# Layer 0's attention placed ahead of the sample selection, with the selection and the search in pieces between its pairs

## What was changed

The change has four parts. `select(4)` is split into six stages (`select_rows(0)` to `(5)`), and it and the 12 search steps no longer run in `values_in`; a new function `beside_pairs` runs one stage and one search step after each of the first six pairs, and four search steps after each later pair. The selection writes into a new buffer `chosen`, placed in the area of masks, in place of a view of `tg`, which the attention uses. The scores of the sample's new keys are copied into `new_scores` at pair 2 and masked at pair 15, where the selection's result is there. The copies of the sample's queries for the keys go from 12 to 8 instructions, with three tiles in each.

```diff
--- before.py
+++ after.py
@@ -185,6 +185,7 @@
         e8, selm, offb = small[0:8, 0:64], small[0:64, 64:72], small[0:32, 232:256]
         sign, need_at, reached, passed = (seek[:, i:i + 1] for i in range(4))
         ramp, onehot = scs[:, 0:16], scs[:, 16:48]
+        new_scores = seek[:, 0:NSAMP]
         passed_out = tg[:, :, :].rearrange("p a t -> p (a t)")[:, 0:PAST + 1]
         prefix, digit, candidate = (bits[:, i:i + 1] for i in range(3))
 
@@ -195,6 +196,7 @@
         a_v = placed("a_v", [P, NBLK, 256], F32, VALUES_AT)
         a_vs = placed("a_vs", [8, 256], F32, VALUES_AT + 3584)
         a_maskb = placed("a_maskb", [P, 1152], F32, VALUES_AT + 1280)
+        chosen = placed("chosen", [P, PAST + 1], F32, VALUES_AT + 1280 + 256)
         a_sc = placed("a_sc", [P, 1152], F32, VALUES_AT + 2432)
 
         b_tiles = a_tiles[:14]
@@ -343,7 +345,7 @@
 
         SHIFTS = [27, 23, 19, 15, 11, 7, 3, 0]
         SEEK_TILE, SEEK_COL = 7, 300
-        Q_PLACED = {"idx": 16, "mem_a": 20, "a": 32, "mem_b": 36, "b": 48}
+        Q_PLACED = {"idx": 16, "mem_a": 20, "a": 28, "mem_b": 32, "b": 44}
         V_MOVED = 16 * 2 * NBLK * 4
         Q_ZEROED = {"a": 1, "idx": 2, "mem_a": 3, "b": 4, "mem_b": 5}
 
@@ -1512,10 +1514,6 @@
                 for i, (g, tb) in enumerate(M["v_units"]):
                     if tb == 4 and M["chunk"] + M["ntiles"] // 2 + g + 2 < M["out_chunk"]:
                         split(M["chunk"] + M["ntiles"] // 2 + g + 2)
-                if M["layer"] == 0:
-                    select(4)
-                    search_steps(12)
-
             def spread(buf, parts, at, step):
                 return buf[parts, at:at + (NSAMP - 1) * step + 1:step]
 
@@ -1531,12 +1529,14 @@
                 dve.wait_ge(q_zeroed, Q_ZEROED[k])
                 lo, hi = slice(0, 64), slice(64, P)
                 if kind == "a":
-                    for t, (ha, hb) in enumerate(PAIRS_A):
-                        for parts, h in ((lo, ha), (hi, hb)):
-                            at = 256 * (t // 3)
-                            to = qa[parts, at:at + 256].rearrange("p (g x) -> p g x", x=64)[:, :, h:h + 49:48]
-                            dve.tensor_copy(to, a_tiles[6 + t][parts, SEQ:T].rearrange("p (g h) -> p g h", h=2))\
-                               .then_inc(q_placed, 1)
+                    for p in range(2):
+                        for parts, h in ((lo, PAIRS_A[3 * p][0]), (hi, PAIRS_A[3 * p][1])):
+                            by_sample = qa[parts, 256 * p:256 * p + 256].rearrange("p (g x) -> p g x", x=64)
+                            for odd in range(2):
+                                at = h + 48 * odd
+                                dve.tensor_copy(by_sample[:, :, at:at + 3],
+                                                tiles[parts, 6 + 3 * p:9 + 3 * p, SEQ + odd:T:2].rearrange("p t g -> p g t"))\
+                                   .then_inc(q_placed, 1)
                 else:
                     to = qmem if kind == "mem" else qblk
                     for t in range(2 if kind == "mem" else 6):
@@ -1624,12 +1624,14 @@
 
                 if k == 1:
                     dve.wait_ge(r_used, items_of("mem", "key", 0)[-1]["r"] + 1)
-                    chain(dve.tensor_tensor_reduce(arow[:, PAST:COLS_A], psf[:, 1024:1024 + NSAMP], scs[:, PAST:COLS_A],
-                                                   -SCALE, -NEG, ALU.add, ALU.min, rs[:, 1:2]))
+                    chain(dve.tensor_copy(new_scores, psf[:, 1024:1024 + NSAMP]))
                     dve.tensor_scalar(mrow[:, :], psf[:, 1536:1536 + MEM], -SCALE, -TAKEN, ALU.mult, ALU.min,
                                       accum_out=rs[:, 2:3]).then_inc(rows_masked, 1)
                 elif k == 14:
                     dve.wait_ge(r_used, items_of("a", "key", 0)[-1]["r"] + 1)
+                    dve.wait_ge(sample_masked, 1)
+                    chain(dve.tensor_tensor_reduce(arow[:, PAST:COLS_A], new_scores, scs[:, PAST:COLS_A], -SCALE, -NEG, ALU.add,
+                                                   ALU.min, rs[:, 1:2]))
                     chain(dve.tensor_tensor_reduce(arow[:, 0:PAST], psf[:, 1024:2048], scs[:, 0:PAST], -SCALE, -NEG, ALU.add,
                                                    ALU.min, rs[:, 4:5]))
                     settle()
@@ -1723,7 +1725,7 @@
                     cols = slice(SC0[which], SC0[which] + (which + 1) * P)
                     return (a_sc[:, cols], tkw[:, 0:(which + 1) * P], a_maskb[:, cols], TOPK_PROMPT,
                             tk[:, which, :])
-                return (scs[:, 0:PAST + 1], work[:, 0:PAST + 1], passed_out, TOPK_SAMPLE, tk[:, 0, :])
+                return (scs[:, 0:PAST + 1], work[:, 0:PAST + 1], chosen[:, :], TOPK_SAMPLE, tk[:, 0, :])
 
             def seek_tables():
 
@@ -1807,29 +1809,40 @@
 
                 sc, wk, out, k, found = search_operands(which)
                 settle()
-                if which < 4:
-
-                    dve.tensor_scalar(out, wk, TAKEN, NEG, ALU.is_gt, ALU.mult).then_inc(mask_ready, 1)
-                    return
+                dve.tensor_scalar(out, wk, TAKEN, NEG, ALU.is_gt, ALU.mult).then_inc(mask_ready, 1)
+
+            def select_rows(stage):
+
+                sc, wk, out, k, found = search_operands(4)
                 least, count, need = found[:, 7:8], found[:, 8:9], found[:, 9:10]
-                chain(dve.tensor_scalar(out, sc, least, 0.0, ALU.is_gt, ALU.add, accum_out=count))
                 settle()
-                chain(dve.tensor_scalar(need, count, -1.0, float(k), ALU.mult, ALU.add))
-                chain(dve.tensor_scalar(sc, sc, least, None, ALU.is_equal))
-                settle()
-                chain(dve.tensor_tensor_scan(wk, sc, sc, 0.0, ALU.add, ALU.max))
-                settle()
-                chain(dve.scalar_tensor_tensor(wk, wk, need, sc, ALU.is_le, ALU.mult))
-                settle()
-                chain(dve.tensor_tensor(out, out, wk, ALU.add))
-                settle()
-                chain(dve.tensor_scalar(sc, out, -1.0, -NEG, ALU.add, ALU.mult))
-
-                settle()
-                chain(dve.tensor_copy(found[:, 0:1], scs[:, PAST:PAST + 1]))
-                settle()
-                dve.tensor_scalar(scs[:, PAST:COLS_A], offp[:, :], found[:, 0:1], None, ALU.add)\
-                   .then_inc(sample_masked, 1)
+                if stage == 0:
+                    chain(dve.tensor_scalar(out, sc, least, 0.0, ALU.is_gt, ALU.add, accum_out=count))
+                elif stage == 1:
+                    chain(dve.tensor_scalar(need, count, -1.0, float(k), ALU.mult, ALU.add))
+                    chain(dve.tensor_scalar(sc, sc, least, None, ALU.is_equal))
+                elif stage == 2:
+                    chain(dve.tensor_tensor_scan(wk, sc, sc, 0.0, ALU.add, ALU.max))
+                elif stage == 3:
+                    chain(dve.scalar_tensor_tensor(wk, wk, need, sc, ALU.is_le, ALU.mult))
+                elif stage == 4:
+                    chain(dve.tensor_tensor(out, out, wk, ALU.add))
+                else:
+                    chain(dve.tensor_scalar(sc, out, -1.0, -NEG, ALU.add, ALU.mult))
+
+                    settle()
+                    chain(dve.tensor_copy(found[:, 0:1], scs[:, PAST:PAST + 1]))
+                    settle()
+                    dve.tensor_scalar(scs[:, PAST:COLS_A], offp[:, :], found[:, 0:1], None, ALU.add)\
+                       .then_inc(sample_masked, 1)
+
+            def beside_pairs(k):
+
+                if k < 6:
+                    select_rows(k)
+                    search_steps(1)
+                else:
+                    search_steps(4)
 
             searched = [0]
 
@@ -1921,7 +1934,7 @@
             tiles_in(A, 6, 16)
             values_in(A)
             place_rows(A, ("mem_a", "a"))
-            attend(pairs[0], lambda k: search_steps(4), rows_step, rows_store)
+            attend(pairs[0], beside_pairs, rows_step, rows_store)
             outputs_rest(A)
             split(A["out_chunk"] + 1)
             tiles_out(A)
```

## The program it belongs to

```python
def mixer_a_prompt(p):
    ...
    def block(t0):
        ...
        sc = indexer_scores(sl(iq), ik, sl(iw), t0 + jnp.arange(Q_BLOCK), pos)
        vals, idx = lax.top_k(sc, n_sel)                       # n_sel = 128
        return gqa_sparse_attend(sl(q), take(kv, idx), jnp.isfinite(vals))
...
def mixer_a_sample(p, kv_pool, kidx_pool, page_table):
    ...
    ik_past = kidx_pool[page_table].reshape(b, PAST_LEN, IDX_DIM)
    ik_all = jnp.concatenate([ik_past, ik], axis=1)            # 1025 keys
    sc = indexer_scores(iq, ik_all, iw, pos, jnp.arange(n_len))
    vals, idx = lax.top_k(sc, n_sel)                           # n_sel = 256
    ...
    o = gqa_sparse_attend(q, kv_sel, jnp.isfinite(vals))
    return o, mq, kv, ik
```

## The kernel as it stood

| | |
|---|---|
| time, median of 3 runs | 2177.58 us (2177.47 to 2182.6) |
| profiled execution, its own time | 2180.17 us |
| span in the profile | 2178.2 us |
| busy: TensorE (PE) / weight loads / VectorE (DVE) / ScalarE (ACT) / GpSimd (POOL) | 96% / 92% / 45% / 33% / 16% |
| mean granted TensorE clock | 0.984 |
| values of layer 0 on TensorE | 572.4 to 586.9 us |
| attention of layer 0 on TensorE | 587.4 to about 715 us |

### Its profile

How to read it: one execution, slowest core, us unless ns; L and a number is a source line. 1 busy time by engine, 2 the same in 40 slices (tenths; PEclk the granted TensorE clock), 3 DMA queues, 4 the chain that set the end, 5 groups by cost and what they waited for, 6 DMA issues and landing times.

```text
span 2178.2 us, 43064 instructions
## 1 busy us (share of the span) xinstructions
PE 2089.2 (96%) x17509; PEld 1996.6 (92%) x17509; DVE 979.4 (45%) x1340; ACT 708.2 (33%) x917; POOL 345.4 (16%) x301
## 2 busy tenths in 40 slices
PE   6999999989889999999999999999998999999997
PEld 6999999987745899999999999999996689999997
DVE  7333333568874443333354333335532353333344
ACT  5332122421256333322243332224223552322232
POOL 2010011132333210001111100011421130100111
PEclk9999999999999999999999999999999999999998
DMA  5324422321455132332244224225236122223212
GB/s 211 134 82 145 165 88 99 128 70 44 157 181 156 59 140 96 131 131 92 75 143 155 96 97 140 102 75 196 87 104 228 46 78 97 77 87 108 97 60 76
DMA packets 60067, 246.57 MB, mean 113 GB/s; under 512 B 8642, under 2 KB 30538, under 8 KB 42930
## 3 DMA queue, kind: packets, MB, share of 16 engines
q1 hardware_dynamic: 58082, 212.31, 29.1%
q10 hardware_dynamic: 1872, 32.67, 4.1%
HBM read 234.67 MB, written 34.80 MB: 124 GB/s over the span
## 4 chain that ended last, share of the span: by engine, by line
PE 89%; DVE 6%; issue 2%; ACT 1%; SPq 1%; DMA 0%; POOL 0%; ACTq 0%; DVEq 0%; POOLq 0%
PE ps L561 82%; PE ps L773 1%; PE ps L792 1%; DVE wl L1347 1%; PE ps L752 1%; PE ps L760 1%; SPq L402 1%; DVE tkw L1804 1%; DVE xl L1360 1%; DVE a_sc L1873 1%; ACT wh L1055 0%; SPq L393 0%; PE ps L850 0%; PE ps L995 0%; DVE tk L1799 0%
## 5 line engine op out<-in xcount | busy, mean ns | idle before, releaser
L561 PE MATMUL ps<-xh,wh 128*128 128x260 f32 x3296 | 667.6, 284 | 5.1 <-DVE memv L1400 3.6
L561 PE MATMUL ps<-xh,wl 128*128 128x260 f32 x3296 | 666.1, 284 | 0.0
L561 PE MATMUL ps<-xl,wh 128*128 128x260 f32 x3296 | 665.1, 283 | 0.0
L1347 DVE TENSOR_TENSOR wl<-raw,wh 128x2048 fp32r<-128x2048 f32 x181 | 420.8, 2325 | 320.5 <-ACT wh L1055 320.5
L561 PEld LDWEIGHTS ps<-xh,wh 128*128 128x128 f32 x3296 | 511.1, 189 | 5.7 <-DVE memv L1400 3.8
L561 PEld LDWEIGHTS ps<-xh,wl 128*128 128x128 f32 x3296 | 510.1, 189 | 0.0
L561 PEld LDWEIGHTS ps<-xl,wh 128*128 128x128 f32 x3296 | 509.0, 189 | 0.0
L1055 ACT ACTIVATE wh<-raw 128x2048 fp32r<-128x2048 f32 x181 | 345.0, 1906 | 348.8 <-PE ps L561 291.0
L561 PE MATMUL ps<-acth,wh 128*128 128x260 f32 x1600 | 322.8, 283 | 5.9 <-DVE actl L1892 5.3
L561 PE MATMUL ps<-actl,wh 128*128 128x260 f32 x1600 | 323.8, 284 | 0.0
L561 PE MATMUL ps<-acth,wl 128*128 128x260 f32 x1600 | 322.8, 283 | 0.0
(11 more groups left out here) (253 smaller groups left out, 1562.7 us busy)
## 6 DMA issues: line engine op xcount, KB each, us to landing
raw<-in_w_ffn_in SPq DMA_DIRECT2D x88, 1024.0 KB, 4.9
raw<-in_w_ffn_out SPq DMA_DIRECT2D x32, 768.0 KB, 4.3
raw<-in_w_ffn_out SPq DMA_DIRECT2D x32, 640.0 KB, 3.9
raw<-in_w_in_b SPq DMA_DIRECT2D x10, 1024.0 KB, 5.0
raw<-in_w_in_a SPq DMA_DIRECT2D x9, 1024.0 KB, 4.9
out_state<-in_state ACTq DMA_DIRECT2D x8, 1022.0 KB, 6.1
ring_w<-in_kpool SPq DMA_DIRECT2D x48, 128.0 KB, 2.4
raw<-in_w_mem SPq DMA_DIRECT2D x4, 1024.0 KB, 6.9
```

The costliest lines, as they stand in the source:

```text
L561: mm = pe.matmul(o, w(kt), moving, start=(kt == 0 and i == 0), stop=(kt == nk - 1 and i == 2))
L1347: dve.tensor_tensor(wl[:, n % 2, :], raw[:, n % 2, :], wh[:, n % 2, :].bitcast(F32), ALU.subtract)\
```

## On the chip

New time over old: 1.0028, so close to no change.

| | before | changed |
|---|---|---|
| time, median (8 runs each) | 2178.78 us | 2185.49 us |
| ratio to before, 95% interval | | 1.0028 (1.0019 to 1.0038) |
| profiled execution / span | 2180.17 / 2178.2 us | 2184.94 / 2183.0 us |

The change makes the kernel 0.28% slower, 6.1 us (0.0028 of 2178.78; the medians are 6.7 us apart). That is under the 0.3% that counts as a change here, but clear of the noise. The busy times of the whole span hardly move (VectorE 979.4 and 977.6 us, TensorE 2089.2 and 2092.4), so the loss is in how the work of the attention is laid out. The attention of the changed kernel begins 2.06 us earlier in its profile (first scores at 585.35 instead of 587.41 us), and ends 5.33 us later.

What follows compares the result with a forecast made beforehand. TensorE was taken to bound the kernel, VectorE the entry of layer 0's attention. Nothing gained before 641 us, 7 us lost by pair 18 and two times 1 us back gave +5 us: 2182.5 us, range 2172 to 2188.

Steps and rivals of the forecast that it cites:

- The first pairs start about 5.5 us earlier: Entry of layer 0's attention: moving the selection and twelve search steps out starts the first pairs some 5.5 us earlier.
- The lead is spent waiting for key pages at pair 14: Fourteenth pair's key products: they begin at about 641 us as before, the last page landing then, so 0 gained.
- Twelve steps fall to pairs 15 to 17 and make pair 18 about 7 us late: After pair 14: twelve left-over search steps cost VectorE 9.1 us, with some 2 to 3 us idle there; +7 us.
- About 2 us comes back: Later attention: about 1 us from the 1.23 us value-page wait at 678.18, and 1 us of small slacks.
- small slacks: Last term of the sum, its place in the kernel not given: 1 us taken back.
- The sum of +5 us, 2182.5 us: Whole kernel: 0 gained before 641 us, then +7 - 1 - 1, giving +5 us and 2182.5 us.
- the way to a slower result, about 2187 us: Thin pairs: TensorE's clock also falls and the key products stretch, about 2187 us; slower by over 0.3% had chance 0.30.

## Looking back

### Why the prediction was right

The direction, the range and the main mechanism held. Two steps missed: the lead of the first pairs was about half of what was forecast, and the sum had no term for TensorE's clock.

The main cause of the measured +0.28% (ratio 1.0028, interval 1.0019 to 1.0038): eleven or twelve steps of the search were taken out of time in which VectorE had nothing else to do, under the products of the values, and came back after pair 14, where they delay TensorE. The time they freed made the first pairs earlier, and was then waited away at pair 14 for the last page of the sample's keys. With eleven steps put back under the values, and nothing else undone, the kernel took 2179.9 us against 2180.44 before (ratio 0.9993); with the whole selection put back instead and the steps left where the change puts them, it took 2185.42 us (1.0025).

Point by point:

- **The first pairs start about 5.5 us earlier.** Right for the first mask only. From the first scores to the first mask it was 6.10 us before and 0.75 us after, 5.35 us less, and TensorE's stall of 6.23 us became 0.88. But ScalarE, which takes the exponential next, was still issuing four output transfers and loading a table (1.28 us), so TensorE stood idle another 3.02 us, and the first pair's transposes came only 2.78 us earlier. This did not hurt the forecast, as any lead was waited away later.
- **The lead is spent waiting for key pages at pair 14.** Right, and tested from both sides. TensorE waited 4.41 us there. A larger lead, from putting the selection back, made the wait 6.07 us and not the kernel faster. Pages issued almost 15 us earlier (the last one 37 us after the first scores instead of 52), by leaving out 24 reads of page numbers, brought the changed kernel from ratio 1.0028 to 1.0000. Why the pages did not move: one queue issues them in order, each preceded in the last three sequences by a read of its number into a register, and it started 2.33 us after the first scores in both kernels. From 587.68 to 637.35 us it was occupied nearly without a gap, so an earlier TensorE or VectorE did not help it. The Trainium skill, page "DMA: Bandwidth & Descriptors", section "Anatomy of one DMA — SWDGE (gpsimd) path", says that a semaphore wait of a transfer happens on the issuing sequencer before dispatch. That section is about GpSimd's path; the trace agrees for SyncE's queue, which stood 7.6 us, until 645.88 us, before it issued the first value page into a slot that the key products had read.
- **Twelve steps fall to pairs 15 to 17 and make pair 18 about 7 us late.** Right. The steps stand there one by one, the last mask is written at 659.87 us instead of 633.74, and the stretch from the end of the key products to pair 18's reciprocal took 6.37 us more. Pair 18 came at 660.41 us against 652.76, 7.65 us later.
- **About 2 us comes back.** Right in size: 2.32 us, of which 1.23 us is TensorE's former wait for a value page and about 1.0 us products that it had already done. The forecast had the second part as "small slacks", without a row for it.
- **The sum of +5 us, 2182.5 us.** Too low by 1.1 us as a difference (6.1 measured by the ratio, 6.7 by the medians); the forecast time is 3.0 us below the measured median, as the median of before also rose by 1.2 us with more runs. The term that the sum left out is the clock. It was named only as the way to a slower result, about 2187 us, and it did come: TensorE's granted clock during pair 14's key products was 0.62 instead of 1.00, and they took 5.91 us instead of 3.64, +2.27 us. That the sum came so near is in part luck, as pair 14's key products began 0.99 us earlier and took part of this back. The clock had fallen ahead of the wait, in the thin pairs: from 620.0 to 627.3 us it was still 1.00, with TensorE busy 3.74 of 7.30 us, and from 627.8 us on it was 0.50. In the kernel before it was 0.50 too, from 633.5 to 639.4 us, but back before the key products. The Trainium skill, page "TensorE: Matmul & The Clock Gate", section "Part 1: The HAM clock gate", says that "the default state is throttled, and activity releases the throttle". The trace agrees: the clock was 0.50 through the 4.41 us in which TensorE waited, the first products behind it take 1.06 us and the last ones 0.60.

What decides the outcome is VectorE's idle time, not TensorE's. VectorE bounds the pairs while search steps remain (busy 20.41 of 21 us from 620 to 641 us). Before, its idle time under the values was 0.45 us of 12.08. After, it idled 11.62 us there, another 7.90 us between the first mask and the key products at pair 7 (before 3.64), 2.17 us of it waiting for ScalarE, and 5.85 us at pair 14. Up to pair 18 it idled 12.1 us more than before, for 2.4 us less work. With the pages early, the wait at pair 14 is 0.20 us, and the loss against the kernel before with the same pages is 0.15%, about half by the middles. That the rest is the idle time at the entry is argued from these sums; no run tried it.

Open: how much of the time the lower clock costs by itself was not tried, as no run changed it alone. In the changed kernel with early pages the key products also began at the lower clock, with no wait ahead of them, and took 4.7 us. The kernel before with early pages gained 0.15%, and its trace does not show where.

### What to carry to other kernels

Before moving a helper engine's work out from under another engine's long stretch to remove a stall at its end, ask what the helper will do in that stretch instead; if nothing, its work is only made later, and it can come back where it delays someone (here twelve steps, 6.37 us). Look at the next engine in the chain as well: with VectorE early, ScalarE was the late one. Ask then what the next fixed arrival is (here a page at the end of a chain of issues, landing as TensorE came), since a lead over it is a wait. When a stage has slack in front of such a wait, fill that slack: with a fixed number of steps for each pair, VectorE sat idle 5.85 us there with twelve steps left to do.

### What the runs showed of the hardware that was not expected

- **Reading page numbers costs as much as issuing the pages.** In the queue a read of a register from the page table takes 0.27 us and the register arithmetic behind it 0.15 us; one number comes each 0.55 us (eight reads in a row start from 609.9 to 613.8 us), about as much as from one page's issue to the next (0.52 us, as in a run of two issues that takes 0.85 us with 0.33 us for each). Leaving out 24 reads ended the issue of the keys 37.2 us after the first scores instead of 52.0.
- **One late page.** In one profiled execution the wait for the last key page ended almost 5 us after its issue, where the median page takes 2.3, and TensorE waited 6.62 us. The product waited for the last of the chain, so the late page was paid in full.
- **The clock fell without a long stall, and came back at different times after the same work.** In the kernel before it was at the lower level from 633.5 to 639.4 us, with TensorE busy all of that time, and the key products behind took 3.64 us. In the same kernel with early pages it was at the lower level from 633.0 to 644.2 us, with TensorE busy throughout as well; it did not wait at the key products at all, and they still took 5.00 us, at a granted clock of 0.72.
